# Choosing the sparse keys: the last rows counted as two halves on different partitions, and the last 24 rows of a projection in three column groups

## The chip, the cores and the metric

The kernel runs on one core of a Trainium2 chip. The metric is the device time in microseconds (us) of one execution, the median over several runs. A profile is one execution recorded by the hardware profiler. The core's engines run side by side and meet through semaphores: TensorE (PE; its weight loads are shown as PEld), VectorE (DVE), ScalarE (ACT), GpSimd (POOL) and SyncE (SP), which issues DMA transfers. SBUF and PSUM have 128 partitions.

## The reference, cut to what matters

The reference is one step of a two-layer decoder for a prompt of L = 1040 rows (16 meta tokens and 1024 tokens) and 8 samples of one new token each with 2048 rows of cache. Layer 0 is attention beside a gated delta network. Layer 1 is sparse attention: a small indexer scores every key for every query, and the 256 best keys are attended. The change lies in layer 1, in the choice of keys and in the projection that runs beside it:

```python
def _odd_project(x, w_in):
    qc, kc, vc, gc, qi, ki, wi = _split_cols(x @ w_in, ODD_COLS)
    ...

def _index_select(qi, wi, ki, pos_q, k_sel):
    dots = jnp.einsum('bqhd,bkd->bqhk', qi, ki).astype(jnp.float32) * IDX_DIM ** -0.5
    score = jnp.einsum('bqh,bqhk->bqk', wi.astype(jnp.float32) * IDX_HEADS ** -0.5, jax.nn.relu(dots))
    admissible = jnp.arange(ki.shape[1])[None, :] <= pos_q[:, None]
    _, idx = lax.top_k(jnp.where(admissible, score, -jnp.inf), k_sel)
    return idx, idx <= pos_q[None, :, None]
```

## The kernel before, in words

Everything is float32 unless said otherwise. The 1048 rows (1040 of the prompt, 8 of the samples) are tiled by 128: eight full tiles and a last one of 24 rows (16 of the prompt, called TAIL, and the 8 samples). `build` (L3441) writes the program as a sequence of blocks; at the end of a block all engines meet, and `recycle` (L3453) frees the semaphores behind a barrier.

**The block of the change** is `choose` (L3300). It has three parts that run side by side; `run` (L345) gives each engine its programs in a fixed order.

*VectorE: the search.* `selected` (L3295) lists seven tensors of scores: six prompt tiles of 128 rows with 384 to 1024 columns, and `chosen_last` (40 rows, 2056 columns). In the last one, rows 0 to 15 hold the prompt's last 16 queries (1040 columns, the rest filled with the lowest float), rows 32 to 39 hold the samples (2056 columns), and the rows between are unused. `search` (L3326) finds for every row the 256th largest score by bisection on the bits of the float. First it counts per row the scores that are at least 0 (L3334), derives a sign and the count that is needed (L3336 to L3339), and multiplies the scores by the sign (L3341). Then a loop of 31 rounds (L3345) settles one bit in each: for each of the seven tensors one instruction compares all elements with the row's candidate, writes the hits as bf16 and adds them up along the row into `count` (L3348); three instructions on 7 columns then compare the counts with the need (L3351), choose the bit to flip (L3352) and form the next candidate (L3353). Each is followed by a wait of the engine on itself (`Steps.after`, L78). Behind the loop the thresholds are written (L3356).

*TensorE and ScalarE: two projections.* First the queries by feature (`feature_programs`, L513; matmuls at L554). Then `token_programs` (L369) projects rows by token for three groups of 512 columns: two of the gate (evacuated with SiLU) and one of keys and values. For a tile of rows, TensorE runs over the groups one after the other (`tile`, L472); for each it makes 8 accumulating matmuls with the rows as the stationary operand (128x128, or 128x24 in the last tile) and the weights streaming (128x512), into a PSUM bank of its own at partition 0 on. In float32 a matmul is recorded as two. ScalarE evacuates each group as soon as its product is done (L441): gates to a stage in SBUF, keys and values straight to their place. A product may start when the evacuation of the same group in the tile before is done (L478, `act_out`). `over_tiles` (L64) runs the eight full tiles as a loop of pairs and then the last 24 rows.

When all nine tiles are evacuated, TensorE transposes the keys (`key_tiles`, L1556, matmuls at L1561) and ScalarE copies them (L495).

*SyncE* loads the weights and stores the staged gates (L416), the last rows after all their groups are evacuated.

**The block before** (`index_scores`, L3106) makes the scores. Near its start VectorE makes four small copies in a row with no wait between them (L3260): the first two write partitions 0 to 63, the last two partitions 64 to 127; the first and the last read SBUF and the others PSUM, each at the partitions that it writes.

**The next block** is `prompt_attention` (L1613). SyncE first loads a table of biases (L1712), a flip matrix (L1713) and gates (L1722); TensorE waits for the first two (L1760).

**The first block of the kernel** (`front`, L96) has a projection by token as well. There the last 24 rows are done by `project_last` (L202): four groups of 512 columns at a time, each group's product at its own 32 partitions of PSUM, with the loop over the 8 chunks outside and over the groups inside (L209):

```python
spot = lambda t, j: COLS * (j % 4) if t == FULL else 0
place = lambda t, j: slice(spot(t, j), spot(t, j) + tile_rows(t))
...
for c in range(KC):
    for j in js:
        last = nc.tensor.matmul(m.ps[place(FULL, j), j, 0:groups[j][1]], ...
```

Of the kernel before, what the change touches and what calls it, by code (L numbers as in the profile page):

```python
# [13 lines left out]
F32 = mybir.dt.float32  # L14
I32 = mybir.dt.int32
BF16 = mybir.dt.bfloat16
ALU = mybir.AluOpType
ACT = mybir.ActivationFunctionType
AX = mybir.AxisListType.X

P = 128
D = 1024
KC = D // P
N_META, SEQ, NB = 16, 1024, 8
L = N_META + SEQ
# [343 lines left out]
def token_programs(own, nc, m, w, groups, tok, tag, two=True, rows=None, kept=None):  # L369

    starts = [sum(g[1] for g in groups[:j]) for j in range(len(groups))]
    width = sum(g[1] for g in groups)
    by_act = [j for j, g in enumerate(groups) if g[3] or not two]
    by_dve = [j for j in range(len(groups)) if j not in by_act]
    n_act, n_dve = len(by_act), len(by_dve)

    stores = []  # L380
    for j, g in enumerate(groups):
        if kept is not None and j == len(groups) - 1:
            continue
        if stores and g[2] == stores[-1][2] + stores[-1][1] - stores[-1][0]:
            stores[-1] = (stores[-1][0], starts[j] + g[1], stores[-1][2])
        else:
            stores.append((starts[j], starts[j] + g[1], g[2]))
    per_tile = 16 * len(stores)
    E = own.enter_context
    wt = E(nc.sbuf_tensor(f"{tag}_w", [P, KC, width], F32))  # L390
    weights = [wt[:, :, a:a + g[1]] for a, g in zip(starts, groups)]
    rows = E(nc.sbuf_tensor(f"{tag}_rows", [P, 2, KC, P], F32)) if rows is None else rows
    stage = E(nc.sbuf_tensor(f"{tag}_stage", [P, 2, max(b for _, b, _ in stores)], F32))
    w_in = [m.sem(f"{tag}_w_in{j}") for j in range(len(groups))]
    rows_ready, product, act_out, dve_out = (
        m.sem(f"{tag}_{x}") for x in ("rows", "product", "act_out", "dve_out"))
    stored = [m.sem(f"{tag}_stored{s}") for s in range(2)]
    wr = w.rearrange("(c p) n -> p c n", p=P)

    def load(sp):  # L400
        for j, g in enumerate(groups):
            sp.dma_start(weights[j], wr[:, :, g[0]:g[0] + g[1]]).then_inc(w_in[j], 16)

    def store(sp):
        for s in range(2):
            sp.sem_inc(stored[s], per_tile)

        def tile(t, turn, slot, r):
            if n_act:
                sp.wait_ge(act_out, n_act * (t + 2))  # L410
                alone(sp, m)
            if n_dve:
                sp.wait_ge(dve_out, n_dve * (t + 2))
                alone(sp, m)
            for a, b, c0 in stores:
                sp.dma_start(tok[bass.ds(t * P, r), c0:c0 + b - a], stage[0:r, slot, a:b]).then_inc(stored[slot], 16)  # L416

        over_tiles(sp, tile)
        sp.wait_ge(stored[0], per_tile * (FULL // 2 + 2))
        sp.wait_ge(stored[1], per_tile * (FULL // 2 + 1))  # L420

    def scalar(act):
        if n_act:
            act.sem_inc(act_out, n_act)

        def stage_rows(t, turn, slot, r):

            nc.scalar.copy(rows[:, slot, :, 0:r], m.actT[:, 0:KC, bass.ds(t * P, r)]).then_inc(rows_ready, 1)  # L428

        def tile(t, turn, slot, r):  # L430
            for j in by_act:
                act.wait_ge(product, len(groups) * t + j + 1)
                if j == by_act[0]:
                    act.wait_ge(stored[slot], per_tile * (turn + 1))
                if kept is not None and j == len(groups) - 1:
                    if isinstance(t, int) and t == FULL:
                        act.wait_ge(m.kv_cleared, 2)
                    dst = kept[0:r, bass.ds(t, 1), :].rearrange("p o c -> p (o c)")
                else:
                    dst = stage[0:r, slot, starts[j]:starts[j] + groups[j][1]]  # L440
                nc.scalar.activation(dst, m.ps[0:r, j, 0:groups[j][1]], ACT.Silu if groups[j][3] else ACT.Copy)\  # L441
                    .then_inc(act_out, 1)
            act.wait_ge(product, len(groups) * (t + 1))

        stage_rows(0, 0, 0, P)
        with act.Fori(0, FULL // 2 - 1) as i:
            stage_rows(2 * i + 1, i, 1, P)
            tile(2 * i, i, 0, P)
            stage_rows(2 * i + 2, i + 1, 0, P)
            tile(2 * i + 1, i, 1, P)  # L450
        stage_rows(FULL - 1, FULL // 2 - 1, 1, P)
        tile(FULL - 2, FULL // 2 - 1, 0, P)
        stage_rows(FULL, FULL // 2, 0, LAST)
        tile(FULL - 1, FULL // 2 - 1, 1, P)
        tile(FULL, FULL // 2, 0, LAST)

    def vector(dve):
        if n_dve:
            dve.sem_inc(dve_out, n_dve)

            def tile(t, turn, slot, r):
                for j in by_dve:
                    dve.wait_ge(product, len(groups) * t + j + 1)
                    if j == by_dve[0]:
                        dve.wait_ge(stored[slot], per_tile * (turn + 1))
                    nc.vector.tensor_copy(stage[0:r, slot, starts[j]:starts[j] + groups[j][1]],
                                          m.ps[0:r, j, 0:groups[j][1]]).then_inc(dve_out, 1)

            over_tiles(dve, tile)

    def tensor(pe):
        def tile(t, turn, slot, r):  # L472
            pe.wait_ge(rows_ready, t + 1)
            for j, g in enumerate(groups):
                pe.wait_ge(w_in[j], 16)
                if j in by_act:
                    pe.wait_ge(act_out, n_act * t + by_act.index(j) + 1)
                else:  # L478
                    pe.wait_ge(dve_out, n_dve * t + by_dve.index(j) + 1)
                for c in range(KC):  # L480
                    last = nc.tensor.matmul(m.ps[0:r, j, 0:g[1]], rows[:, slot, c, 0:r],  # L481
                                            weights[j][:, c, :],
                                            start=(c == 0), stop=(c == KC - 1))
                last.then_inc(product, 1)

        over_tiles(pe, tile)

    def tensor_keys(pe):
        pe.wait_ge(act_out, n_act * (NT + 1))
        key_tiles(nc, m).then_inc(product, 1)  # L490

    def scalar_keys(act):
        act.wait_ge(product, len(groups) * NT + 1)
        for dst, bank in turned_keys(m):
            nc.scalar.copy(dst, bank)  # L495

    return load, store, tensor, scalar, tensor_keys, scalar_keys
# [2802 lines left out]
def choose(nc, m, io):  # L3300
# [9 lines left out]
    with ExitStack() as own:  # L3310
# [3 lines left out]
        hits = sb("hits", [P, wmax], BF16)  # L3314
        count, need, below, extra = (sb(x, [P, NTL]) for x in ("count", "need", "below", "extra"))
        sign, thresh = m.sign, m.thresh
        cand, flip = sb("cand", [P, NTL], I32), sb("flip", [P, NTL], I32)
        bits = sb("bits", [P, BITS])
        next_bits = sb("next", [P, BITS], I32)
# [6 lines left out]
        def search(dve):  # L3326
            steps = Steps(dve, step)
            V = nc.vector
            dve.memset(count[:], 0.0)
            for j, (x, r) in enumerate(tiles):  # L3330
                dve.memset(extra[:, j:j + 1], float(x.shape[-1] + 1 - 2 * TOPK))
            steps.after(dve.memset(cand[:], 1 << (BITS - 1)))
            for j, (x, r) in enumerate(tiles):
                steps.after(V.tensor_scalar(hits[0:r, 0:x.shape[-1]], x[0:r], 0.0, None, ALU.is_ge, ALU.add,  # L3334
# [5 lines left out]
            for j, (x, r) in enumerate(tiles):  # L3340
                last = V.tensor_scalar(x[0:r], x[0:r], sign[0:r, j:j + 1], None, ALU.mult)  # L3341
                steps.after(last)
            dve.wait_ge(bits_in, 32)
            LOOP = NTL + 3
            with dve.Fori(0, BITS) as i:  # L3345
                steps_i = Steps(dve, loop_step, LOOP * i)
                for j, (x, r) in enumerate(tiles):
                    ins = V.tensor_scalar(hits[0:r, 0:x.shape[-1]], x[0:r], cand[0:r, j:j + 1].bitcast(F32), None,  # L3348
                                          ALU.is_ge, ALU.add, accum_out=count[0:r, j:j + 1])
                    steps_i.after(ins)  # L3350
                steps_i.after(V.tensor_tensor(below[:], count[:], need[:], ALU.is_lt))  # L3351
                steps_i.after(V.tensor_scalar(flip[:], below[:], bits[:, bass.ds(i, 1)], None, ALU.mult))  # L3352
                steps_i.after(V.scalar_tensor_tensor(out=cand[:], in0=cand[:], scalar=next_bits[:, bass.ds(i, 1)],  # L3353
                                                     in1=flip[:], op0=ALU.bitwise_xor, op1=ALU.bitwise_xor))
                assert steps_i.n == LOOP
# [233 lines left out]
```

## Time and profile before

| | |
|---|---|
| time, median of 3 runs | 2503.56 us (2503.22 to 2504.62) |
| the profiled execution | 2500.09 us |
| its span, first to last instruction | 2497.8 us |
| TensorE matmul busy | 2171.3 us (87%) |
| VectorE busy | 1110.0 us (44%) |
| ScalarE busy | 679.7 us (27%) |
| GpSimd busy | 274.5 us (11%) |

Busy shares are averages over blocks with different limits. The block `choose` lies between about 1731 and 2048 us of the span. Times of instructions are counted from the start of the span, and an instruction is given as its start and its length. A line such as L3348 is a line of the kernel before. Releasers (in brackets in the timeline) are inferred by the profiler from semaphore events. The granted clock is the share of TensorE's full 2.4 GHz: 1.00 is 2.4 GHz and 0.50 is 1.2 GHz.

### The profile page before, as it was taken

Reading aid. Unit: us, or ns where it says so; the run is one execution under the profiler, and the core shown is the slowest. Engines: PE = TensorE matmul, PEld = TensorE weight load, DVE = VectorE, ACT = ScalarE, POOL = GpSimd, SP = SyncE. Lnnn points to the kernel's source line nnn. Section 1 sums busy time; section 2 is a strip of 40 time slices with the busy share of each in tenths; the row PEclk is TensorE's granted clock in tenths of the full one; section 3 lists DMA queues with packets and bytes.
Section 4 is the critical chain, followed back from the end, with each engine's and each line's share of the span. In section 5 each row is a group of like instructions: output and inputs, shape, how many; then the busy total and the mean of one; then the engine's idle time right before and its main releaser. Section 6 shows DMA issues by size and latency. Waiting matters only on the chain. (4 is left out here: it accounts for less than half of the span.)

```text
span 2497.8 us, 30500 instructions
## 1 busy us (share of the span) xinstructions
PE 2171.3 (87%) x9834; PEld 1300.7 (52%) x9834; DVE 1110.0 (44%) x2450; ACT 679.7 (27%) x1573; POOL 274.5 (11%) x365
## 2 busy tenths in 40 slices
PE   7999899998888877898499888967999968997898
PEld 3444466664877764566244444623654425774343
DVE  1000000543566546998212211058888876651022
ACT  3221000221333325677200111034011106652010
POOL 0000000001233301211211120030000000002320
PEclk9999999997999976999689999979999989997999
DMA  7000011000000012000453553023100011004962
GB/s 260 35 34 34 21 51 50 22 20 12 5 9 5 10 46 77 20 17 9 145 172 118 179 186 112 17 61 106 44 9 25 25 45 60 18 9 141 323 194 99
DMA packets 127125, 176.35 MB, mean 71 GB/s; under 512 B 22944, under 2 KB 96609, under 8 KB 125953
## 3 DMA queue, kind: packets, MB, share of 16 engines
q1 hardware_dynamic: 93544, 126.34, 15.3%
q0 software_dynamic: 10640, 26.15, 3.3%
q10 hardware_dynamic: 22800, 22.13, 2.8%
q8 instruction: 72, 1.18, 0.2%
q14 instruction: 69, 0.56, 0.1%
HBM read 146.09 MB, written 28.56 MB: 70 GB/s over the span
## 5 line engine op out<-in xcount | busy, mean ns | idle before, releaser
L554 PE MATMUL banks<-actT 128*128 128x350 f32 (+1 forms) x960 | 283.8, 459 | 7.8 <-ACTq L564 7.8
L554 PEld LDWEIGHTS banks<-actT 128*128 128x128 f32 x960 | 182.9, 191 | 107.8 <-ACTq L564 8.0
L198 PE MATMUL banks<-fr_w,actT 128*128 128x512 f32 (+1 forms) x640 | 237.1, 528 | 0.0
L481 PE MATMUL banks<-ptg_w,heads 128*128 128x512 f32 (+1 forms) x432 | 185.8, 592 | 1.7 <-ACT heads L428 1.7
L3348 DVE TENSOR_SCALAR_CACHE_REDUCE ch_hits<-c_chosen,ch_cand 128x384 bf16<-128x384 f32 (+1 forms) x186 | 175.8, 945 | 21.2 <-DVE ch_cand L3353 15.4
L198 PEld LDWEIGHTS banks<-fr_w,actT 128*128 128x128 f32 x640 | 113.2, 192 | 124.8 <-issue 124.7
L2464 PE MATMUL banks<-a_weights,actT 128*128 128x512 f32 x384 | 171.9, 605 | 0.0
L481 PEld LDWEIGHTS banks<-ptg_w,heads 128*128 128x128 f32 (+1 forms) x432 | 77.7, 180 | 109.3 <-issue 109.3
L2464 PEld LDWEIGHTS banks<-a_weights,actT 128*128 128x128 f32 x384 | 73.3, 195 | 97.9 <-issue 97.9
L1840 ACT ACTIVATE aa_prob<-aa_prob,aa_mx 128x128 f32<-128x128 f32 (+7 forms) x128 | 98.1, 767 | 95.7 <-DVE aa_mx L1941 95.7
L619 PE MATMUL banks<-actT,kv_rows 128*128 128x350 f32 (+1 forms) x384 | 120.5, 474 | 1.0 <-PEq L347 1.0
L302 DVE COPY fr_stage<-banks 128x512 f32<-128x512 f32 (+3 forms) x18 | 7.6, 427 | 227.1 <-PE banks L198 220.3
L619 PEld LDWEIGHTS banks<-actT,kv_rows 128*128 128x128 f32 x384 | 74.4, 196 | 47.6 <-issue 10.6
L1782 PE MATMUL banks<-heads 64*128 64x512 f32 (+3 forms) x384 | 86.3, 554 | 4.2 <-DVE aa_bias L1897 2.4
L571 DVE COPY b_qkvT<-banks 128x350 f32 (+1 forms) x18 | 9.4, 522 | 167.9 <-PE banks L554 167.9
L1813 PE MATMUL banks<-kv_rows,aa_probT 128*128 128x128 f32 x576 | 80.8, 287 | 2.3 <-ACT aa_o L1858 1.5
L1813 PE MATMUL banks<-kv_rows,ac_probT 128*128 128x128 f32 x576 | 80.2, 286 | 2.8 <-ACT ac_o L1858 2.3
L1772 PE MATMUL banks<-heads 128*128 128x512 f32 (+3 forms) x192 | 74.5, 499 | 2.4 <-DVE ac_bias L1897 2.4
L1813 PEld LDWEIGHTS banks<-kv_rows,ac_probT 128*128 128x128 f32 x576 | 71.8, 197 | 8.9 <-issue 4.5
L1813 PEld LDWEIGHTS banks<-kv_rows,aa_probT 128*128 128x128 f32 x576 | 73.2, 200 | 6.0 <-ACT aa_probT L1849 2.8
L3348 DVE TENSOR_SCALAR_CACHE_REDUCE ch_hits<-c_chosen_last,ch_cand 40x2056 bf16<-40x2056 f32 x31 | 72.7, 2346 | 1.1
L1796 PE MATMUL banks<-ident,aa_mix 128*128 128x128 f32 x288 | 47.3, 292 | 28.5 <-DVE aa_mix L1962 15.8
(528 smaller groups left out, 3477.4 us busy)
## 6 DMA issues: line engine op xcount, KB each, us to landing
tok_rows<-fr_stage SPq DMA_DIRECT2D x8, 1028.0 KB, 3.9
fr_w<-w_in_e_dram SPq DMA_DIRECT2D x8, 1024.0 KB, 23.4
c_pages<-cache_c_k_dram SPq DMA_DIRECT2D x54, 128.0 KB, 3.2
a_pages<-cache_a_k_dram POOLq DMA_DIRECT2D x50, 128.0 KB, 3.4
a_pages<-cache_a_k_dram SPq DMA_DIRECT2D x50, 128.0 KB, 3.3
c_pages<-cache_c_k_dram POOLq DMA_DIRECT2D x49, 128.0 KB, 3.5
actT<-w_in_e_dram SPq DMA_DIRECT2D x6, 1024.0 KB, 5.5
a_weights<-w_out_e_dram SPq DMA_DIRECT2D x3, 2048.0 KB, 13.2
```

Source lines behind the costliest of these rows:

```text
L198: last = nc.tensor.matmul(m.ps[:, j, 0:g[1]], m.actT[:, c, t * P:t * P + P], weights[j][:, c, :], start=(c == 0), stop=(c == KC - 1))
L481: last = nc.tensor.matmul(m.ps[0:r, j, 0:g[1]], rows[:, slot, c, 0:r], weights[j][:, c, :], start=(c == 0), stop=(c == KC - 1))
L554: last = nc.tensor.matmul(m.ps[:, NS * j + k, 0:tn], wring[:, s, c, j * P:(j + 1) * P], m.actT[:, c, t0:t0 + tn], start=(c == 0), stop=(c ...
L571: copy(part[2][:, bass.ds(4 * i + 2 * s + j, 1), t0:t0 + tn], m.ps[:, NS * j + k, 0:tn]).then_inc(first_out if j == 0 else second_out, 1)
L619: last = nc.tensor.matmul(m.ps[:, bank(u), 0:tn], wring[:, n % 2, c, k // NS * P:(k // NS + 1) * P], m.actT[:, c, t0:t0 + tn], start=(c == ...
L1772: last = nc.tensor.matmul(region(n, 0, 0, w, w1), m.qT[:, h, p.q0:p.q0 + p.R], m.kT[:, h // G, w:w1], start=True, stop=True)
L1782: last = nc.tensor.matmul(region(n, c, k, w0, w1), m.qT[half, h, p.q0:p.q0 + p.R], m.kT[half, h // G, w0:w1], start=True, stop=True)
L1796: last = nc.tensor.transpose(m.ps[:, turn_bank(n, k), (b - b0) * P:(b - b0 + 1) * P], src[:, b * P:b * P + P], m.ident[:])
L1813: last = nc.tensor.matmul(out_place(n), probT[:, n % 2, b, 0:p.R], m.v[:, b, h // G * P:h // G * P + P], start=(b == 0), stop=(b == p.nb - 1))
L1840: nc.scalar.activation(dst, dst, ACT.Exp, scale=-1.0, bias=mx[0:p.R, n % 2, 2, c:c + 1], accum_out=den[0:p.R, n % 4, c:c + 1]).then_inc(s[ ...
L2464: last = nc.tensor.matmul(m.ps[:, BANK + j, :], m.actT[:, c, t * P:t * P + P], wt(c)[:, j * 512:(j + 1) * 512], start=(c == 0), stop=(c == ...
L3348: ins = V.tensor_scalar(hits[0:r, 0:x.shape[-1]], x[0:r], cand[0:r, j:j + 1].bitcast(F32), None, ALU.is_ge, ALU.add, accum_out=count[0:r, ...
```

## The change

Two edits, both in the block `choose`.

*The search.* The 40 rows of `chosen_last` are copied once, after the multiplication by the sign, into a new tensor `split` of 104 rows and 1028 columns: the first half of each row to partitions 0 to 39 and the second half to partitions 64 to 103 (halves of 520 columns for the 16 prompt rows and of 1028 for the samples; all else is filled with the lowest float before). These are four copies, and a fifth copies the needed counts of these rows to partitions 64 to 103. In each round the count over 40x2056 is replaced by one over 104x1028 at the head of the round, and two additions add the two partial counts into `count`, once for partitions 0 to 39 and once for partitions 64 to 103, so that both halves follow the same candidate. One wait stands behind the two, and a round has eleven waits in place of ten. For the 16 prompt rows the needed count is reckoned from 1040 columns, as the filling is not multiplied by the sign any more.

*The last 24 rows.* TensorE waits for all three evacuations of the eighth tile, then makes the matmuls of the three groups with the loop over the chunks outside and over the groups inside; group j writes to PSUM partitions from 32 j on. ScalarE reads them there.

```diff
--- before.py
+++ after.py
@@ -438,7 +438,8 @@
                     dst = kept[0:r, bass.ds(t, 1), :].rearrange("p o c -> p (o c)")
                 else:
                     dst = stage[0:r, slot, starts[j]:starts[j] + groups[j][1]]
-                nc.scalar.activation(dst, m.ps[0:r, j, 0:groups[j][1]], ACT.Silu if groups[j][3] else ACT.Copy)\
+                row = 32 * j if isinstance(t, int) and t == FULL else 0
+                nc.scalar.activation(dst, m.ps[row:row + r, j, 0:groups[j][1]], ACT.Silu if groups[j][3] else ACT.Copy)\
                     .then_inc(act_out, 1)
             act.wait_ge(product, len(groups) * (t + 1))
 
@@ -483,7 +484,21 @@
                                             start=(c == 0), stop=(c == KC - 1))
                 last.then_inc(product, 1)
 
-        over_tiles(pe, tile)
+        def last_rows(t, turn, slot, r):
+            pe.wait_ge(rows_ready, t + 1)
+            pe.wait_ge(act_out, n_act * (t + 1))
+            for c in range(KC):
+                for j, g in enumerate(groups):
+                    last = nc.tensor.matmul(m.ps[32 * j:32 * j + r, j, 0:g[1]], rows[:, slot, c, 0:r], weights[j][:, c, :],
+                                            start=(c == 0), stop=(c == KC - 1))
+                    if c == KC - 1:
+                        last.then_inc(product, 1)
+
+        assert not n_dve and len(groups) <= 4
+        with pe.Fori(0, FULL // 2) as i:
+            tile(2 * i, i, 0, P)
+            tile(2 * i + 1, i, 1, P)
+        last_rows(FULL, FULL // 2, 0, LAST)
 
     def tensor_keys(pe):
         pe.wait_ge(act_out, n_act * (NT + 1))
@@ -3314,6 +3329,8 @@
         hits = sb("hits", [P, wmax], BF16)
         count, need, below, extra = (sb(x, [P, NTL]) for x in ("count", "need", "below", "extra"))
         sign, thresh = m.sign, m.thresh
+        ROWS, OTHER, HALF, TAIL_HALF = SAMPLE_ROW + NB, 64, (PAST + NB) // 2, L // 2
+        split, part = sb("split", [OTHER + ROWS, HALF]), sb("part", [OTHER + ROWS, 1])
         cand, flip = sb("cand", [P, NTL], I32), sb("flip", [P, NTL], I32)
         bits = sb("bits", [P, BITS])
         next_bits = sb("next", [P, BITS], I32)
@@ -3327,8 +3344,11 @@
             steps = Steps(dve, step)
             V = nc.vector
             dve.memset(count[:], 0.0)
+            dve.memset(split[:], -float(np.finfo(np.float32).max))
             for j, (x, r) in enumerate(tiles):
-                dve.memset(extra[:, j:j + 1], float(x.shape[-1] + 1 - 2 * TOPK))
+                last = dve.memset(extra[:, j:j + 1], float(x.shape[-1] + 1 - 2 * TOPK))
+            steps.after(last)
+            dve.memset(extra[0:TAIL, NTL - 1:NTL], float(L + 1 - 2 * TOPK))
             steps.after(dve.memset(cand[:], 1 << (BITS - 1)))
             for j, (x, r) in enumerate(tiles):
                 steps.after(V.tensor_scalar(hits[0:r, 0:x.shape[-1]], x[0:r], 0.0, None, ALU.is_ge, ALU.add,
@@ -3340,14 +3360,25 @@
             for j, (x, r) in enumerate(tiles):
                 last = V.tensor_scalar(x[0:r], x[0:r], sign[0:r, j:j + 1], None, ALU.mult)
                 steps.after(last)
+            col = slice(NTL - 1, NTL)
+            for rows, n in ((slice(0, TAIL), TAIL_HALF), (slice(SAMPLE_ROW, ROWS), HALF)):
+                for k in range(2):
+                    at = slice(OTHER * k + rows.start, OTHER * k + rows.stop)
+                    last = V.tensor_copy(split[at, 0:n], m.chosen_last[rows, n * k:n * k + n])
+            steps.after(V.tensor_copy(need[OTHER:OTHER + ROWS, col], need[0:ROWS, col]))
             dve.wait_ge(bits_in, 32)
-            LOOP = NTL + 3
+            LOOP = NTL + 4
             with dve.Fori(0, BITS) as i:
                 steps_i = Steps(dve, loop_step, LOOP * i)
-                for j, (x, r) in enumerate(tiles):
+                steps_i.after(V.tensor_scalar(hits[0:OTHER + ROWS, 0:HALF], split[:], cand[0:OTHER + ROWS, col].bitcast(F32),
+                                              None, ALU.is_ge, ALU.add, accum_out=part[:]))
+                for j, (x, r) in enumerate(tiles[:-1]):
                     ins = V.tensor_scalar(hits[0:r, 0:x.shape[-1]], x[0:r], cand[0:r, j:j + 1].bitcast(F32), None,
                                           ALU.is_ge, ALU.add, accum_out=count[0:r, j:j + 1])
                     steps_i.after(ins)
+                for at in (slice(0, ROWS), slice(OTHER, OTHER + ROWS)):
+                    ins = V.tensor_tensor(count[at, col], part[0:ROWS], part[OTHER:OTHER + ROWS], ALU.add)
+                steps_i.after(ins)
                 steps_i.after(V.tensor_tensor(below[:], count[:], need[:], ALU.is_lt))
                 steps_i.after(V.tensor_scalar(flip[:], below[:], bits[:, bass.ds(i, 1)], None, ALU.mult))
                 steps_i.after(V.scalar_tensor_tensor(out=cand[:], in0=cand[:], scalar=next_bits[:, bass.ds(i, 1)],
```

## Rows read from the trace of the kernel before

**Rows 1.** The page: its first line, and the engines of the chain of waits.

```profile
span 2497.8 us, 30500 instructions
...
PE 6%; DMA 1%; SPq 0%; DVE 0%; issue 0%; ACT 0%; DVEq 0%
```

**Rows 2.** Busy time by stretch: PE, PEld, DVE, ACT, POOL (instructions), clock, DMA, GB/s.

```profile
2011.56:2032.40 20.84, 20.78 (x49) 4.86 (x48) 18.76 (x37) 1.79 (x4) 0.00 (x0) 1.00 0.07 26
...
1746.17:2047.40 301.23, 286.96 (x787) 143.26 (x785) 269.80 (x528) 44.23 (x70) 0.00 (x0) 0.99 0.07 26
...
2032.40:2047.40 15.00, 2.45 (x18) 1.98 (x18) 13.39 (x27) 2.79 (x7) 0.00 (x0) 0.75 0.03 7
```

**Rows 3.** Timeline, end of the block (start, length, engine, line).

```profile
2033.02 2.45 PE L1561 MATMUL banks<-ident,kv_rows 128*128 128x128 f32 x18 [0.68 <-ACT kv_rows L441]
...
2035.56 2.22 ACT L495 COPY heads<-banks 128x512 f32<-128x512 f32 x6 [2.59 <-PE banks L1561]
...
2047.22 0.17 DVE L3356 TENSOR_TENSOR c_thresh<-ch_cand,c_sign 128x7 f32<-128x7 f32 x1 [0.21 <-DVE ch_cand L3353]
...
2048.28 0.41 SPq L1712 DMA_DIRECT2D ac_o<-bias_rows  x1
```

**Rows 4.** Timeline, VectorE, one round of the search.

```profile
2036.41 0.17 DVE L3351 TENSOR_TENSOR ch_below<-ch_count,ch_need 128x7 f32<-128x7 f32 x1
...
2042.42 1.28 DVE L3348 TENSOR_SCALAR_CACHE_REDUCE ch_hits<-c_chosen,ch_cand 128x1024 bf16<-128x1024 f32 x1
...
2043.74 2.35 DVE L3348 TENSOR_SCALAR_CACHE_REDUCE ch_hits<-c_chosen_last,ch_cand 40x2056 bf16<-40x2056 f32 x1
...
2046.13 0.17 DVE L3351 TENSOR_TENSOR ch_below<-ch_count,ch_need 128x7 f32<-128x7 f32 x1
```

**Rows 5.** Groups by shape, the block (busy us, mean ns of one).

```profile
L3348 DVE TENSOR_SCALAR_CACHE_REDUCE ch_hits<-c_chosen_last,ch_cand 40x2056 bf16<-40x2056 f32 x31 | 72.7, 2346 | 1.1
...
L3348 DVE TENSOR_SCALAR_CACHE_REDUCE ch_hits<-c_chosen,ch_cand 128x1024 bf16<-128x1024 f32 x31 | 39.6, 1278 | 1.1
```

**Rows 6.** Timeline, VectorE, small operations with waits, and copies without.

```profile
1645.76 0.17 DVE L3260 COPY ix_qs<-heads 64x16 f32<-64x16 f32 x1
1645.85 0.35 DVE L3260 COPY ix_qs<-banks 64x16 f32<-64x16 f32 x2
1646.21 0.17 DVE L3260 COPY ix_qs<-heads 64x16 f32<-64x16 f32 x1
...
1740.11 0.17 DVE L3336 TENSOR_SCALAR ch_below<-ch_count 128x7 f32<-128x7 f32 x1
1740.32 0.17 DVE L3337 TENSOR_SCALAR c_sign<-ch_below 128x7 f32<-128x7 f32 x1
```

**Rows 7.** Groups by shape, VectorE: clearing, multiplying by the sign, copying.

```profile
L3248 DVE MEMSET c_chosen<- 128x1024 f32 x1 | 0.9, 912 | 0.2 <-issue 0.2
...
L3341 DVE TENSOR_SCALAR c_chosen<-c_chosen,c_sign 128x1024 f32<-128x1024 f32 x1 | 0.8, 753 | 0.0
...
L3341 DVE TENSOR_SCALAR c_chosen<-c_chosen,c_sign 128x512 f32<-128x512 f32 x1 | 0.5, 485 | 0.0
...
L314 DVE COPY halves_wide<-halves 128x384 f32<-128x384 f32 x1 | 0.5, 542 | 0.0
```

**Rows 8.** The eighth tile's last evacuation; the first block's last 24 rows.

```profile
2011.67 0.60 ACT L441 ACTIVATE kv_rows<-banks 128x512 f32<-128x512 f32 x1 [6.27 <-PE banks L481]
...
L209 PE MATMUL banks<-fr_w,actT 128*24 128x512 f32 x64 | 7.1, 593 | 0.0
...
268.88 7.43 PE L209 MATMUL banks<-fr_w,actT 128*24 128x512 f32 x80
...
276.00 1.82 ACT L262 ACTIVATE fr_stage<-banks 24x512 f32<-24x512 f32 x3 [8.11 <-PE banks L209]
```

**Rows 9.** Busy time by stretch, after the block; the clock stands behind POOL.

```profile
2043.00:2054.00 11.00, 0.00 (x0) 0.00 (x0) 3.85 (x8) 0.00 (x0) 0.00 (x0) 0.50 0.42 131
...
2054.00:2057.00 3.00, 2.87 (x4) 1.32 (x5) 0.00 (x0) 0.00 (x0) 0.00 (x0) 0.50 0.35 90
```

## The prediction

> **What bounds the kernel now.** I began with the page: the span is 2497.8 us [rows 1]. The chain of waits covers some 7% of the span, at its very end, and doesn't reach the stage that is changed, so that stage is read by itself. First the busy time by stretch [rows 2]: from 1746.17 to 2047.40 VectorE (third number) is busy for 269.8 of 301.2 us, and in 2032.40 to 2047.40 TensorE (first) has 2.45 us of work and VectorE 13.4. Then the timeline of the stage's end [rows 3]: TensorE's last transposes start at 2033.02, ScalarE's last copies of keys end at 2035.56 + 2.22 = 2037.78, but VectorE writes the thresholds until 2047.22 + 0.17 = 2047.39, and SyncE's first load of the next stage follows at 2048.28. So VectorE's search ends last, 9.6 us behind the branch of TensorE and ScalarE. Any gain is what the later of the two branches wins, and beyond 9.6 us both have to win. Nothing of the next stage starts before that meeting point, so its shift is the shift of the end.
>
> Inside the search [rows 4]: one round goes from the compare at 2036.41 to the next at 2046.13, 9.72 us (31 rounds in 301.2 us agree, 9.717 each). The 40-row, 2056-wide count holds 2046.13 - 2043.74 = 2.39 of it, the 1024-wide one 2043.74 - 2042.42 = 1.32. By shape [rows 5] they take 2.346 and 1.278 us: 1.035 ns for each element along a partition, while 40 rows cost no less than 128 would.
>
> **The halved count.** The new count is 104 rows by 1028, that is 1.32 us + 4 x 1.035 ns = 1.324 us from start to start. Against 2.39 us it saves 1.066 us a round. It moves to the head of the round; the pause at the loop's turn stands ahead of whichever count is first, so the place costs nothing.
>
> **The two small adds.** Each round gains two 40x1 adds, with one wait behind the second. The round's eleventh wait is part of the pace that I use. The trace has no such add, so I bound it [rows 6]. Small operations on 7 columns, each with a wait, start 0.21 us apart (1740.11, 1740.32) and last 0.17. Four small copies without waits show two ways: the second starts 0.09 us behind the first, on the same partitions; the second and third, on different ones, together take 0.35, one whole after the other, and the fourth starts at 1646.21, again when the third is done. The lower end for the pair is 0.09 + 0.21 = 0.30 us, the upper 2 x 0.21 = 0.42; a gain is excluded, as both are added work. I take 0.17 + 0.21 = 0.38, because the second add writes on other partitions than the first and each reads two places that start on different ones, as the copies that don't overlap. The Trainium skill (VectorE: DVE Perf Modes, section "Two Vector instructions with no wait between them") holds an instruction until all earlier ones are done if an input or its output starts in another group of 32 partitions than the last one's. By that rule the pair is 0.38 and the time 2486.1; if the adds overlapped as the first two copies do, 0.30 and 2483.6.
>
> A round then saves 1.066 - 0.38 = 0.686 us, 31 rounds 21.3 us.
>
> **Ahead of the loop.** These additions lie on VectorE's path with nothing to cover them [rows 7]. The clearing of 104x1028 is priced by the 128x1024 one, 0.912, so 0.92 us, with the small clearing and its wait 0.1 more: 1.02. The four copies (two of 520, two of 1028 columns) have no equal. Nearest in operands and width are the multiplications by the sign, from SBUF to SBUF with a scalar: 512 in 0.485, 1024 in 0.753, hence 0.489 and 0.755, together 2.49 us. Dearer is the copy of 384 in 0.542; at its fixed part with 1.035 ns an element they are 0.68 and 1.21, together 3.79. I take 2.49, with 0.1 for four starts without overlap, and 0.21 for the copy of the 40 needs with its wait: 2.80 (upper 4.1; no lower than about 2.5). The sum is 1.02 + 2.80 = 3.8 us (upper 5.1). All this happens under TensorE's long projections and touches only VectorE.
>
> VectorE's branch gains 21.3 - 3.8 = 17.5 us and ends at 2029.9.
>
> **The other branch must come in below that** [rows 8]. Today the 48 matmuls of the last rows hold TensorE for 20.8 us from 2011.56 on [rows 2]. The added wait asks for all three evacuations of the eighth tile; the third ends at 2011.67 + 0.60 = 2012.27, so TensorE starts at about 2012.3, 0.7 later than now. Queued behind the wait are only these matmuls and the transposes of keys. The first stage of the kernel holds a model: 64 such matmuls, four groups side by side, start at 268.88 and the first evacuation starts at 276.00, 7.12 later. The same sixteen steps with three groups are no shorter than that, and at the most the 20.8 us of today. I take 7.1, since the shapes, the row count and the layout are the model's. All three products now come together, at 2019.4, and ScalarE takes them in one go, 1.82 us in the model: 2021.2. From the start of the transposes to the end of the key copies is 4.76 us [rows 3], so the branch ends at 2021.3 + 4.76 = 2026.1, 3.8 us under VectorE. SyncE's last store is issued at about 2021.3 too and has 8 us for landing. Reading PSUM at partitions 32 and 64 adds no instruction.
>
> TensorE then idles from 2023.8 (transposes of 2.45 us) to about 2036.5 (today it starts again at 2054, 6.6 us behind the thresholds), less than now. Now it starts again at a granted clock of 0.50, the lower level (1.2 GHz), after such an idle stretch [rows 9]; I keep that. Were the clock not to fall, half of the 3 us stretch at 0.50 could be won, 1.5 us.
>
> **Sum.** The stage ends 17.5 us earlier. The profiled execution took 2500.09 us (span 2497.8), so its counterpart is 2482.6; the median of the runs is 3.5 us above that execution, and I take the shift from it: 2503.56 - 17.5 = 2486.1 us.
>
> **Rivals.**
> - *The adds overlap.* Then 31 x 0.08 = 2.5 us more are won, 2483.6. For: the first two copies [rows 6]. Against: the other copies, on different partitions as here. Chance 0.12. The floor is the other branch: with its end at 2026.1 no more than 21.3 us can be won, 2482.3.
> - *The three groups don't run side by side.* TensorE ends at 2012.3 + 20.8 = 2033.1, three evacuations 2035.0, keys out at 2039.8: that branch becomes the bound, with 7.6 us won, 2496.0. Against: 64 matmuls in 7.12 us in the same layout. It decides once the last rows take over 10.9 us. Chance 0.05.
> - *Slower: the count goes by rows times columns.* Halving the columns and taking 104 rows for 40 would then make the count 2.346 x (104 x 1028)/(40 x 2056) = 3.05 us; with 0.04 to the next start and the adds a round grows by 1.08, and the run by 33.5 + 3.8 = 37 us, 2541. The point of no gain is a count of 2.39 - 0.38 - 3.8/31 = 1.89 us from start to start. Against: 128x1024 is cheaper than 40x2056 [rows 5]. Chance 0.02.
> - *The change doesn't reach the end.* What the search wins is lost again in the next stage, by a clock that is lower for longer or a load that has to be waited for: 2503. For: that stage starts at the low clock. Against: its first loads are issued only after the search and move with it [rows 3], and its idle stretch before becomes shorter. Chance 0.03.
>
> **How the numbers follow.** The forecast has 0.78. Its range: at the low end the floor of 2482.3 with the first rival inside, less 0.8 for the scatter of the runs (2503.22 to 2504.62): 2481.5. At the high end adds at 0.42 (1.2 more) and dear copies (1.3 more): 2488.6, with 1.4 of scatter 2490.0. That leaves out only the rivals of 0.05, 0.02 and 0.03, and some misjudgement of my own. A difference of 0.2%, 5 us, is about what a measurement of this kernel can tell from none. Faster by more than that: the forecast, overlap and the serial groups, 0.95; within: 0.03; slower: 0.02.
>
> **What would show it.** Right: the new count at 1.28 us, 31 times; a round of 9.03 us; adds of about 0.16, the second no sooner than 0.16 behind the first; the loop beginning 3.8 us later; the last rows' products ready 7.1 us after their first matmul; keys out near 2026 and thresholds near 2030. Wrong: a round over 9.3 us, copies that together take over 4 us, three evacuations that start after 2023, or a next stage whose length differs from today's.

## The result and the profile after

| | before | after |
|---|---|---|
| time, median | 2503.39 us (4 runs) | 2480.84 us (4 runs, 2475.58 to 2484.99) |
| ratio, with 95% interval | | 0.9908 (0.9886 to 0.993) |
| the profiled execution, its span | 2500.09, 2497.8 us | 2478.19, 2476.0 us |

The forecast was 2486.1 us with a range of 2481.5 to 2490.0. The kernel became faster as forecast, but the median lies 0.7 us below the range. Three far longer executions (2554.64 and 2985.42 us of *groups only*, 10702.45 us of *two more rounds*) are left out of the ratios and intervals given below, but not of the medians.

The page of the kernel after begins with its span; it is 21.8 us shorter than [rows 1]:

```profile
span 2476.0 us, 30598 instructions
```

The end of the block in the timeline of the kernel after, the answer to [rows 3] (start, length, engine, line; most lines have moved):

```profile
2012.00 7.06 PE L492 MATMUL banks<-ptg_w,heads 128*24 128x512 f32 x48 [0.78 <-ACT kv_rows L442]
...
2019.11 1.20 ACT L442 ACTIVATE ptg_stage<-banks 24x512 f32<-24x512 f32 x2 [7.26 <-PE banks L492]
...
2020.33 0.59 ACT L442 ACTIVATE kv_rows<-banks 24x512 f32<-24x512 f32 x1
...
2020.98 3.30 PE L1576 MATMUL banks<-ident,kv_rows 128*128 128x128 f32 x18 [1.92 <-ACT kv_rows L442]
...
2024.37 2.22 ACT L510 COPY heads<-banks 128x512 f32<-128x512 f32 x6 [3.44 <-PE banks L1576]
...
2028.71 0.17 DVE L3387 TENSOR_TENSOR c_thresh<-ch_cand,c_sign 128x7 f32<-128x7 f32 x1 [0.21 <-DVE ch_cand L3384]
...
2029.77 0.41 SPq L1727 DMA_DIRECT2D ac_o<-bias_rows  x1
```

TensorE's last rows take 7.06 us (20.8 in [rows 2]); the first evacuation starts 7.1 us behind their first matmul, the third ends at 2020.92, the keys come out at 2024.37 + 2.22 = 2026.59. The thresholds are written at 2028.88. So VectorE still ends the block, 2.3 us behind the other branch, and SyncE's first load follows 0.9 us later as before.

The search by shape, VectorE of the kernel after (busy us, mean ns of one), the answer to [rows 5, 7]:

```profile
L3373 DVE TENSOR_SCALAR_CACHE_REDUCE ch_hits<-ch_split,ch_cand 104x1028 bf16<-104x1028 f32 x31 | 39.8, 1283 | 15.6 <-DVE ch_cand L3384 15.4 <-DVE ch_need L3368 0.2
...
L3380 DVE TENSOR_TENSOR ch_count<-ch_part 40x1 f32<-40x1 f32 x62 | 9.7, 156 | 1.5
...
L3367 DVE COPY ch_split<-c_chosen_last 8x1028 f32<-8x1028 f32 x2 | 1.4, 688 | 0.0
...
L3347 DVE MEMSET ch_split<- 104x1028 f32 x1 | 0.9, 915 | 0.2 <-issue 0.2
...
L3367 DVE COPY ch_split<-c_chosen_last 16x520 f32<-16x520 f32 x2 | 0.8, 420 | 0.0
```

The halved count takes 1.283 us (2.346 for the whole one), an add 0.156, the four copies 0.688 and 0.420 each, the clearing 0.915. One round of the search, timeline of the kernel after, the answer to [rows 4]:

```profile
2018.61 0.17 DVE L3382 TENSOR_TENSOR ch_below<-ch_count,ch_need 128x7 f32<-128x7 f32 x1
...
2027.27 0.33 DVE L3380 TENSOR_TENSOR ch_count<-ch_part 40x1 f32<-40x1 f32 x2
...
2027.62 0.17 DVE L3382 TENSOR_TENSOR ch_below<-ch_count,ch_need 128x7 f32<-128x7 f32 x1
```

A round takes 2027.62 - 2018.61 = 9.01 us (9.72 before). The pair of adds starts at 2027.27 and the next instruction 0.35 us later; two of 0.156 in 0.33 leave no overlap.

Where did 21.8 us come from? VectorE's last write of scores and its first instruction in the block (it clears `kv_rows`) in the kernel before:

```profile
1730.96 0.15 DVE L3290 TENSOR_TENSOR c_chosen_last<-banks,ix_own 8x8 f32<-8x8 f32 x1
1731.55 0.48 DVE L3367 MEMSET kv_rows<- 128x512 f32 x1 [0.45 <-PEq L3148]
```

The same two in the kernel after, with the four copies (one line for both shapes) and the first count of the loop:

```profile
1730.54 0.14 DVE L3305 TENSOR_TENSOR c_chosen_last<-banks,ix_own 8x8 f32<-8x8 f32 x1
1731.13 0.48 DVE L3398 MEMSET kv_rows<- 128x512 f32 x1 [0.45 <-PEq L3163]
...
1746.71 2.26 DVE L3367 COPY ch_split<-c_chosen_last 16x520 f32<-16x520 f32 x4
...
1749.35 1.28 DVE L3373 TENSOR_SCALAR_CACHE_REDUCE ch_hits<-ch_split,ch_cand 104x1028 bf16<-104x1028 f32 x1 [0.23 <-DVE ch_need L3368]
```

From that clearing to the end of the thresholds there were 315.8 us and are 297.8: 18.1 us are the block's. The other 3.7 us lie in blocks that the change doesn't touch. The next two kinds of fence are busy times by stretch (stretch, length, busy PE, PEld, DVE, ACT, POOL with counts, then granted clock, DMA share, GB/s). The gated delta network and the last samples in the kernel before:

```profile
619.50:927.60 308.10, 253.40 (x1951) 231.32 (x1951) 181.22 (x303) 112.01 (x386) 93.20 (x84) 0.93 0.05 15
...
2306.30:2493.90 187.60, 168.60 (x791) 74.39 (x791) 34.38 (x58) 19.25 (x35) 35.03 (x65) 0.94 0.63 213
```

The same two, and the indexer's scores between them, in the kernel after:

```profile
622.00:925.00 303.00, 246.73 (x1950) 224.91 (x1951) 179.83 (x302) 112.10 (x386) 93.43 (x84) 0.95 0.05 15
...
1636.00:1730.50 94.50, 59.96 (x260) 21.21 (x260) 68.64 (x85) 43.79 (x61) 20.98 (x40) 0.82 0.17 47
...
2288.90:2472.20 183.30, 166.22 (x791) 73.44 (x791) 34.44 (x59) 19.29 (x35) 35.04 (x65) 0.95 0.65 219
```

The delta block is 5.1 us shorter at a granted clock of 0.95 in place of 0.93, with as many matmul records (1950 and 1951), and it lies ahead of the change; the last samples are 4.3 us shorter at 0.95 in place of 0.94. Others went the other way (the first samples are 3.4 us longer). Whether these differences belong to the change was the open question.

### The profile page after: what moved, and what is told of

Read it like the earlier page. It is cut to its first block and busy times, and to the rows that moved or that the text cites. A ratio compares the mean times of both kernels' runs of the same rounds, so it can differ in the third digit from the quotient of the medians.

```text
span 2476.0 us, 30598 instructions
## 1 busy us (share of the span) xinstructions
PE 2154.4 (87%) x9834; PEld 1295.8 (52%) x9834; DVE 1089.0 (44%) x2519; ACT 680.7 (27%) x1573; POOL 275.0 (11%) x365
## 3 DMA queue, kind: packets, MB, share of 16 engines
q1 hardware_dynamic: 93544, 126.34, 15.5%
## 5 line engine op out<-in xcount | busy, mean ns | idle before, releaser
L482 PE MATMUL banks<-ptg_w,heads 128*128 128x512 f32 x384 | 165.1, 592 | 1.7 <-ACT heads L428 1.7
L1855 ACT ACTIVATE aa_prob<-aa_prob,aa_mx 128x128 f32<-128x128 f32 (+7 forms) x128 | 98.4, 769 | 94.4 <-DVE aa_mx L1956 94.3
L482 PEld LDWEIGHTS banks<-ptg_w,heads 128*128 128x128 f32 x384 | 72.9, 190 | 93.6 <-issue 93.6
L3204 PE MATMUL banks<-heads 64*128 64x512 f32 (+5 forms) x208 | 50.6, 612 | 23.6 <-ACT ix_relu L3242 23.6
```

The costliest lines, as they stand in the source:

```text
L1855: nc.scalar.activation(dst, dst, ACT.Exp, scale=-1.0, bias=mx[0:p.R, n % 2, 2, c:c + 1], accum_out=den[0:p.R, n % 4, c:c + 1]).then_inc(s[ ...
L3204: last = nc.tensor.matmul(dots(n, parity, c, c1), m.qiT[rows, a, t * P:t * P + R], m.kiT[rows, c:c1], start=True, stop=True)
```

## The experiments

Two theories. **A (scatter):** what lies outside the block differs between executions of any kernel by several us; the change is worth its 18.1 us. **B (the shift pays more than itself):** blocks that start earlier gain on top. In a third, **C**, the changed program is faster elsewhere by itself, without the shift. For each kernel I give the ratio to the kernel before in the same session. *The change* has 4 runs to compare with (median 2503.39 us), *the change again*, *search only*, *groups only* and *two more rounds* have 29 (median 2501.16 us, 2492.54 to 2511.34), the others 20 (2502.61 us, 2491.36 to 2509.04). The *block* is counted from the start of VectorE's last write of scores to SyncE's first load behind it, in the kernel before from 1730.96 to 2048.28:

| kernel | block, us | ratio (95%) |
|---|---|---|
| before | 317.3 | |
| the change | 299.2 | 0.9908 (0.9886 to 0.993) |
| the change again | 299.2 | 0.9936 (0.9911 to 0.9961) |
| the change, third | 299.2 | 0.9939 (0.9918 to 0.996) |
| search only | 307.7 | 0.9964 (0.995 to 0.9979) |
| groups only | 317.4 | 0.9988 (0.9969 to 1.0008) |
| two more rounds | 317.1 | 0.9997 (0.9981 to 1.0014) |
| groups in one place | 308.6 | 0.9956 (0.9939 to 0.9973) |
| a wait between the adds | 299.9 | one run, 2480.75 us |
| halves made by GpSimd | 297.0 | 0.9934 (0.9909 to 0.9958) |

**The change again.** No edit.

> The changed kernel once more, with more runs and a second profile. Of the 21.8 us by which the span got shorter, 18.1 fell inside the block of the change and 3.7 outside. Theory A (scatter): what lies outside the block differs from execution to execution by several us, so the block is again 18.1 us shorter and the rest has another sum; the median lies between 2480 and 2487. Theory B (the shift pays more than itself): the blocks behind gain again some 3 us, in the last samples; the median lies at 2480 or below.

Measured: 2485.65 us (6 runs, 2478.85 to 2491.22). Its profile repeats the one before it almost to the tenth up to the last block, and there it differs:

```profile
622.00:925.00 303.00, 246.84 (x1951) 224.98 (x1951) 179.75 (x302) 111.84 (x386) 93.32 (x84) 0.95 0.05 15
...
2288.70:2476.20 187.50, 168.80 (x791) 74.40 (x791) 34.37 (x58) 19.25 (x35) 34.94 (x65) 0.94 0.63 213
```

The delta block is again 303.0 us at 0.95, but the last samples take 187.5 at 0.94, as in the kernel before, where they took 183.3 at 0.95 in the first profile of the same program. So the 4.3 us there do not belong to the change. From SyncE's first load behind the block to the end of that stretch the kernel before takes 2493.9 - 2048.3 = 445.6 us; the changed kernel took 442.4 in its first profile and 446.5 in this one. That speaks for A.

**Search only.** The last 24 rows go as before.

```diff
-        last_rows(FULL, FULL // 2, 0, LAST)
+        over_tiles(pe, tile)
```

> Only the search is changed; the last 24 rows go group by group as before. The block should then be bound by TensorE and ScalarE, whose keys came out at 2037.78 in the profile of before, 9.6 us ahead of the thresholds: the block 9.6 us shorter, the thresholds done some 9 us before the keys. Theory A: 2494 with a few us of scatter. Theory B: 9.6 and up to 3 us more, 2491. If the groups do not matter: 2485, with the block 18 us shorter.

Measured: 2494.22 us, and the block 9.6 us shorter, as expected. Timeline of this kernel, end of the block:

```profile
2035.86 0.17 DVE L3372 TENSOR_TENSOR c_thresh<-ch_cand,c_sign 128x7 f32<-128x7 f32 x1 [0.21 <-DVE ch_cand L3369]
...
2042.38 2.22 ACT L495 COPY heads<-banks 128x512 f32<-128x512 f32 x6 [2.60 <-PE banks L1561]
...
2045.48 0.41 SPq L1712 DMA_DIRECT2D ac_o<-bias_rows  x1
```

The thresholds are done at 2036.03 and the keys only at 2044.60; the next load follows the keys. The search's 18 us are worth 9.6 when the other branch stays.

**Groups only.** The search is the one before.

> Only the last 24 rows are changed; the search is as before and ends the block. Keys out at about 2026.6, thresholds still at 2047.4, the block unchanged: 2503.4, within 0.1%. If TensorE's earlier end counted by itself (a lower load on memory, a clock that stays up): 2500 or less.

Measured: 2500.91 us and the block 317.4 us, the time the same within its interval. The interval is too wide to rule out the 3.4 us of the rival in the expectation; the profile shows nothing of them, neither in the block nor behind it (445.5 us, counted as above). Timeline of this kernel:

```profile
2023.18 3.09 PE L1576 MATMUL banks<-ident,kv_rows 128*128 128x128 f32 x18 [1.92 <-ACT kv_rows L442]
...
2026.36 2.22 ACT L510 COPY heads<-banks 128x512 f32<-128x512 f32 x6 [3.23 <-PE banks L1576]
...
2049.01 0.17 DVE L3371 TENSOR_TENSOR c_thresh<-ch_cand,c_sign 128x7 f32<-128x7 f32 x1 [0.21 <-DVE ch_cand L3368]
```

The keys are out at 2028.58, 20.6 us ahead of the thresholds. They wait; the last rows' gain by itself doesn't reach the end.

**Two more rounds.** The whole change, and the block as long as before.

```diff
-    BITS = 31
+    BITS = 33
...
-            steps.after(dve.memset(cand[:], 1 << (BITS - 1)))
+            steps.after(dve.memset(cand[:], 1 << 30))
```

(The two added columns of the tables of bits are zero.)

> The whole change, with 33 rounds in place of 31: the last two have a bit of zero and flip nothing. They cost 2 x 9.03 = 18.06 us, so the block is as long as before, and all that follows starts when it did before. Theory A: 2503.4 (the rest scatters). Theory B (the shift pays): 2503.4, without scatter, as nothing is shifted. Theory C (the changed program is faster outside the block by itself): 2499 to 2500.

Measured: 2501.18 us, 0.9997, and the block 317.1 us. With its 18 us given back, nothing of the change is seen in the time. The interval (0.9981 to 1.0014) reaches 4.8 us down and still takes in the 3.4 to 4.4 us of C, so this speaks against C only weakly. But behind the block, counted as above, this profile takes 445.5 us, against 445.6 in the kernel before. The scatter of this kernel is as large as that of the others (2493.98 to 2508.05), so it isn't the shift that makes it.

**Groups in one place.**

```diff
-                    last = nc.tensor.matmul(m.ps[32 * j:32 * j + r, j, 0:g[1]], ...
+                    last = nc.tensor.matmul(m.ps[0:r, j, 0:g[1]], ...
```

> The whole change, but the products of the three groups all lie at PSUM partitions 0 to 23 of their banks, in the same order of matmuls. If it is the separate partitions that let the groups run side by side, the 48 matmuls take 20.6 us in place of 7.06, the first evacuation starts at about 2033, the keys come out at about 2040, the thresholds are done at 2029, and the block is 8 us shorter than before in place of 18: 0.997 of the time before. If it is the order of the loops alone, the block is 18 us shorter: 0.993.

Measured: the block 308.6 us, 8.7 less than before. TensorE's and then all engines' timeline of this kernel:

```profile
2006.56 20.76 PE L492 MATMUL banks<-ptg_w,heads 128*24 128x512 f32 x48 [0.78 <-ACT kv_rows L442]
...
2023.17 0.17 DVE L3387 TENSOR_TENSOR c_thresh<-ch_cand,c_sign 128x7 f32<-128x7 f32 x1 [0.21 <-DVE ch_cand L3384]
...
2025.69 0.59 ACT L442 ACTIVATE ptg_stage<-banks 24x512 f32<-24x512 f32 x1 [19.27 <-PE banks L492]
...
2028.00 2.45 PE L1576 MATMUL banks<-ident,kv_rows 128*128 128x128 f32 x18 [0.68 <-ACT kv_rows L442]
...
2030.54 2.22 ACT L510 COPY heads<-banks 128x512 f32<-128x512 f32 x6 [2.59 <-PE banks L1576]
```

The same 48 matmuls in the same order take 20.76 us: the order of the loops alone gains nothing, and it takes the separate partitions to let the groups run side by side. Whether these would be enough with the groups one after the other, no run shows. (In this profile the block begins 5.5 us earlier than in the changed kernel's first, so all its times are earlier than the expected ones.) The thresholds are done at 2023.34 and the keys at 2032.76. The ratio, 0.9956, is a little better than the 0.997 expected, and the interval takes in 0.9965, which is 8.7 us.

**A wait between the adds.**

```diff
-                steps_i.after(ins)
+                    steps_i.after(ins)
```

> A wait between the two adds of each round. If the second add already starts only when the first is done, as its start 0.16 us behind the first seemed to show, the wait adds the 0.04 us between an end and the next start: the pair 0.40 in place of 0.36 us and the block 1.2 us longer. If the adds overlapped by half, as the copies on the same partitions do: 0.08 more a round, 2.6 us.

Timeline of this kernel, VectorE:

```profile
2029.67 0.35 DVE L3380 TENSOR_TENSOR ch_count<-ch_part 40x1 f32<-40x1 f32 x2
...
2030.05 0.17 DVE L3382 TENSOR_TENSOR ch_below<-ch_count,ch_need 128x7 f32<-128x7 f32 x1
```

The pair takes 0.38 us from start to next start in place of 0.35, and the block is 0.7 us longer. This is under the 1.2 expected for an add that waits anyway, and far from the 2.6 of one that overlaps: the second add starts when the first is done, with the wait or without.

**Halves made by GpSimd.**

```diff
-            dve.memset(split[:], -float(np.finfo(np.float32).max))
...
+        def make_halves(gp):
+            gp.memset(split[:], -float(np.finfo(np.float32).max)).then_inc(filled, 1)
+            gp.wait_ge(filled, 1)
+            gp.wait_ge(signed, 1)
+            for rows, n in ((slice(0, TAIL), TAIL_HALF), (slice(SAMPLE_ROW, ROWS), HALF)):
+                for k in range(2):
+                    at = slice(OTHER * k + rows.start, OTHER * k + rows.stop)
+                    nc.gpsimd.tensor_copy(split[at, 0:n], m.chosen_last[rows, n * k:n * k + n]).then_inc(halves_made, 1)
```

(The half-wide count moves behind the six others, with a wait on `halves_made` ahead of it.)

> Clearing and the four copies go to GpSimd, and the half-wide count to the end of the round, so that the first round's six other counts cover the copies. VectorE's branch loses 0.92 + 2.26 us: thresholds some 3.2 us earlier than in the changed kernel, 300.0 - 5 after the block's start. The keys' branch, which came out 2.3 us ahead of the thresholds, then ends the block: it is 2.3 us shorter than the change's. If GpSimd's copies take longer than the 5.9 us of cover, or slow VectorE down where both use the memory, the gain is smaller or a loss. 2.3 us is 0.1% and not to be seen in the time; the profile decides.

Measured: the block 297.0 us, 2.3 less than the change's, as expected. Timeline of this kernel:

```profile
1729.70 0.95 POOL L3352 MEMSET ch_split<- 104x1028 f32 x1 [52.19 <-POOLq L3169]
...
1744.61 3.46 POOL L3358 COPY ch_split<-c_chosen_last 16x520 f32<-16x520 f32 x4 [13.95 <-DVEq L3380]
...
1750.86 1.28 DVE L3391 TENSOR_SCALAR_CACHE_REDUCE ch_hits<-ch_split,ch_cand 104x1028 bf16<-104x1028 f32 x1
...
2023.16 2.22 ACT L516 COPY heads<-banks 128x512 f32<-128x512 f32 x6 [3.50 <-PE banks L1582]
...
2024.26 0.17 DVE L3401 TENSOR_TENSOR c_thresh<-ch_cand,c_sign 128x7 f32<-128x7 f32 x1 [0.21 <-DVE ch_cand L3398]
...
2026.30 0.41 SPq L1733 DMA_DIRECT2D ac_o<-bias_rows  x1
```

GpSimd clears in 0.95 and copies in 3.46 us, done at 1748.07, before the count that reads the halves at 1750.86. The thresholds are done at 2024.43 and the keys at 2025.38, which now end the block. It is the shortest block of all, but its median of 2483.44 us can't be told from the change's.

**The change, third.** No edit.

> The changed kernel a third time. Theory A (the block is 18.1 us shorter, the rest scatters): the ratio's interval takes in 0.9928, and so do, pooled, the three measurements; the lengths of the blocks that are the same in both kernels differ between this profile and the others by several us, with the granted clock of the block. Theory B (the blocks behind pay 3 us or more): 0.991 or below again.

Measured: 2485.05 us (9 runs, 2477.11 to 2493.23), the interval takes in 0.9928 (2502.61 less 18.1). The delta block of this profile, and the indexer's scores in the kernel with a wait between the adds:

```profile
621.10:931.70 310.60, 255.99 (x1951) 233.76 (x1951) 181.30 (x303) 111.97 (x386) 93.11 (x84) 0.91 0.05 15
```

```profile
1633.10:1732.30 99.20, 60.93 (x260) 20.82 (x260) 68.66 (x85) 43.76 (x61) 20.98 (x40) 0.80 0.16 45
```

The same delta block takes 310.6 us at a granted clock of 0.91, 7.6 more than in the other two profiles of the same kernel; the scores take 99.2 at 0.80 and 94.5 at 0.82. Over the ten profiles, of all programs, the delta block runs from 303.0 to 310.6, the first samples from 380.3 to 385.6, the scores from 94.3 to 99.3, the last samples from 183.3 to 187.8. The delta block's length goes with its granted clock, whatever the program: 303.0 at 0.95 (four profiles), 304.2 at 0.94, 308.1 at 0.93 (two, one of them the kernel before), 309.4 at 0.92 and 310.6 at 0.91 (two). TensorE's records in the delta block are as many, but their busy time grows from 246.7 to 256.0 us. Behind the block this profile takes 446.4 us. That the clock is the cause of these lengths is read from the rows; no run sets the clock. What makes it fall in one execution and not in another stays open.

The differences to the kernel before in the three measurements are 22.6, 15.5 and 17.6 us; weighted by their 4, 6 and 9 runs, 18.0. The block alone says 18.1. Taken together, the means of the 53 runs of the kernel before and of the 19 of the change lie 17.3 us apart, with a 95% interval of 14.5 to 20.0. That takes in the 18.1 us of A and leaves out the 21 to 22 that B and C come to.

## Why the prediction was right or wrong, point by point

- *What bounds the block, and the order of its two branches*: right. VectorE ends last with and without the change, and search only and groups only show that each edit needs the other: 9.6 and 0 us alone, 18.1 together.
- *The halved count*: 1.283 us measured for 1.28 foretold. The position at the head of the round cost nothing: the pause ahead of the first count of a round is 15.6 us in all, and the same stands ahead of the count that was first before.
- *The adds*: 0.35 for 0.38, as each lasts 0.156 and not 0.17. The choice between overlap and none was right, though its reading of [rows 6] was rough: the fourth copy writes on the same partitions as the third and yet starts only when that is done, so the partitions that are written don't decide alone. Here, with a wait put between the adds, the pair takes 0.38, hardly more. The Trainium skill (VectorE: DVE Perf Modes, section "Two Vector instructions with no wait between them") holds the second add until the first is done, and the trace agrees: two adds of 0.156 us take 0.33.
- *31 rounds*: 279.4 us from 1749.35 to 2028.71, against 301.05: 21.7 won for 21.3.
- *Ahead of the loop*: 1749.35 - 1731.13 = 18.22 us for 14.62, so 3.6 for 3.8. The copies took 2.26 for 2.49; the dear end can be dropped.
- *The other branch*: 2026.59 for 2026.1. The last rows took what the model of the first block said. Missed was that the transposes behind the pause would take 3.30 us in place of 2.45.
- *The shift passes to the end one for one*: right. Two more rounds took all of it back.
- *The range*: this is the step that failed: "less 0.8 for the scatter of the runs (2503.22 to 2504.62)". Three runs that happened to lie close together were taken for the whole scatter, and the 0.8 isn't worked out from them either (the lowest is 0.3 below their median). In 29 runs the same kernel spreads from 2492.54 to 2511.34, so a median of four runs can lie some us off, and so can the starting point of the sum: 2503.56 from three runs, 2501.16 and 2502.61 from 29 and 20. The prediction had signs of this in hand: the profiled execution, at 2500.09, lies 3.1 us below the lowest of the three runs, and its own estimate of what a measurement can tell was 5 us.
- *What the 5.3 us to 2480.84 are made of*: the forecast itself missed 0.6 us of the block's 18.1. The other 4.7 us are not the block's, and both repeats, at 2485.65 and 2485.05, lie inside the range. The first measurement was taken at a higher clock: its four executions have a mean granted clock of 0.9310, the 15 of the repeats one of 0.9286. In the 49 runs of the kernel before in the experiments an execution is on the mean 1.6 us longer for each 0.001 of clock that it has less (correlation -0.88). As an estimate from these runs, that makes 3.8 of the 5.0 us between the means of the first measurement and of the repeats. So the miss is a matter of which executions were drawn; the mean of all 19, 2484.5 us, lies 1.6 us under the forecast.

## What to carry to other kernels

A block that ends with two branches pays only what the later one wins: price both, and make the second edit only if the first lets the other branch become the bound. An instruction whose time goes by the elements along a partition is shortened by folding its rows onto idle partitions, as long as joining the parts costs less than the half that was saved. Before a range is given, the scatter has to be taken from many runs, or from how much the same block differs between several profiles: three close runs say little.

## What the runs showed of the hardware that was not expected

The clock fell while the transposes ran. Ahead of them TensorE makes a pause of 1.92 us, in which the three evacuations run one after the other. Busy time by stretch, kernel after: the transposes, and the first matmuls of the next block:

```profile
2020.98:2024.30 3.32, 3.30 (x18) 2.64 (x18) 3.18 (x9) 0.00 (x0) 0.00 (x0) 0.70 0.13 30
...
2035.65:2038.65 3.00, 3.00 (x4) 1.45 (x5) 0.00 (x0) 0.00 (x0) 0.00 (x0) 0.50 0.37 90
```

The transposes ran at a granted clock of 0.70 on the mean and took 3.30 us, against 2.45 us at 1.00 in the kernel before, where TensorE had paused 0.68 us. During the pause and the first microsecond of the transposes the clock was still at 1.00; then it fell to 0.50. With the groups in one place the pause was 0.68 us again, and the transposes took 2.45. So it is in all ten profiles: 3.09 to 3.38 us in the seven with a pause of 1.92, 2.45 in the three with 0.68. But the same seven also have the 7.06 us of matmuls side by side ahead of the pause, in place of 20.8 us one after the other. Which of the two matters, no run separates. Of the 13.7 us that the last rows gave back to TensorE, the keys' branch lost 0.85 again in this way. The next block's first matmuls start at 0.50, as before [rows 9].

The other surprise is the size of the scatter of a program on one core: 2492.54 to 2511.34 us in 29 runs of the kernel before, and 7.6 us in one block between profiles of the same program, at a granted clock of 0.95 or 0.91.
